# A decoder layer on eight cores: the attention bias added by the vector engine, and the scores of the two key blocks issued apart

## What was changed

Before, PE added the bias to the scores: the bias was split into two bf16 parts (BH, BL), and both were multiplied with an identity matrix into the scores' bank. Now a DVE addition in PSUM adds the bias in f32 (B). The scores of the two key blocks are two calls with a convolution unit between them; they own banks 0 and 1, and 2 and 3, and the convolution uses banks 4 and 5 alone up to step 7. The last product of the attention's norm (`att_N`) is issued one step later. At the end of the mixer, the squares of the convolution, its normed products, the second halves of the output projection and the row sums of the next norm are issued in another grain or place.

```diff
--- before.py
+++ after.py
@@ -275,11 +275,10 @@
         def mk_a_mix(e):
             ns["cuT"] = M.take(e, "cuT_sb", [128, 4, 1152], BF16)
             ns["vaug"] = M.take(e, "vaug_sb", [128, 9, 2, 128], BF16)
+            ns["B"] = M.take(e, "B_sb", [128, 2, 1024], F32)
             ns["uS"] = M.take(e, "uS_sb", [128, 2, 512], F32)
             ns["bS"] = M.take(e, "bS_sb", [128, 2, 512], F32)
             ns["pT"] = M.take(e, "pT_sb", [128, 2, 4, 512], BF16)
-            ns["BH"] = M.take(e, "BH_sb", [128, 2, 1024], BF16)
-            ns["BL"] = M.take(e, "BL_sb", [128, 2, 1024], BF16)
             ns["atmp"] = M.take(e, "atmp_sb", [128, 2, 512], F32)
         overlay(mk_a, mk_a_lead, mk_a_mix)
         rs = [M.take(es, "rs%d_sb" % i, [128, 512], F32) for i in range(3)]
@@ -316,7 +315,7 @@
         hq, ht, T, qT, kT = ns["hq"], ns["ht"], ns["T"], ns["qT"], ns["kT"]
         A, ah, p1b, u2b, u3b, slb, sqb = ns["a"], ns["ah"], ns["p1"], ns["u2"], ns["u3"], ns["sl"], ns["sq"]
         cuT, vaug, uS, bS, pT = ns["cuT"], ns["vaug"], ns["uS"], ns["bS"], ns["pT"]
-        BH, BL, atmp, anf, anb = ns["BH"], ns["BL"], ns["atmp"], ns["anf"], ns["anb"]
+        B, atmp, anf, anb = ns["B"], ns["atmp"], ns["anf"], ns["anb"]
         xh, identf, hsl = ns["xh"], ns["identf"], ns["hsl"]
 
         psall = es.enter_context(nc.psum_tensor("psall", [128, 8, 512], F32))
@@ -1038,11 +1037,10 @@
             kv(0)
             norm_t1()
             qs(0)
-
-            need("bias")
-            S.op("dve", lambda e: e.tensor_copy(out=BH[:], in_=eb[:]), reads=[eb.k()], writes=[BH.k()])
-            S.op("dve", lambda e: e.tensor_tensor(out=eb[:], in0=eb[:], in1=BH[:], op=ALU.subtract), reads=[eb.k(), BH.k()], writes=[eb.k()])
-            S.op("dve", lambda e: e.tensor_copy(out=BL[:], in_=eb[:]), reads=[eb.k()], writes=[BL.k()])
+            for jc in range(2):
+                S.op("dve", lambda e, jc=jc: e.scalar_tensor_tensor(out=B[:, jc, :], in0=eb[:, jc, :], scalar=8.0, in1=mk[:, jc, :],
+                                                                    op0=ALU.mult, op1=ALU.add),
+                     reads=[eb.k(jc), mk.k(jc)], writes=[B.k(jc)])
             if st == 0:
                 kv("h")
             kv(1)
@@ -1054,7 +1052,7 @@
             def cbank(pool):
                 if cwide[0]:
                     return bank6()
-                return bankM() if pool == "M" else bankS()
+                return bankM()
             ub_ = [0, 0]
 
             def conv_uc(i, t, cs):
@@ -1106,44 +1104,38 @@
                 r = next_rs()
                 rstd_of(b, 512, 1.0 / 512, r)
 
-                def cmul(e):
-                    for i in range(4):
-                        col = G_CONVN + i
-                        inst = e.scalar_tensor_tensor(out=mix[:, 4 + i, tsl(t)], in0=conv[:, i, tsl(t)],
-                                                      scalar=gains[:, col:col + 1], in1=r[:], op0=ALU.mult, op1=ALU.mult)
-                    return inst
-                S.op("dve", cmul, reads=[conv.k(slice(None), tsl(t)), r.k(), gains.k()], writes=[mix.k(slice(4, 8), tsl(t))])
+                for i in range(4):
+                    S.op("dve", lambda e, i=i: e.scalar_tensor_tensor(
+                        out=mix[:, 4 + i, tsl(t)], in0=conv[:, i, tsl(t)], scalar=gains[:, G_CONVN + i:G_CONVN + i + 1], in1=r[:],
+                        op0=ALU.mult, op1=ALU.mult),
+                        reads=[conv.k(i, tsl(t)), r.k(), gains.k()], writes=[mix.k(4 + i, tsl(t))])
 
             if st == 0:
                 S.op("act", lambda e: e.activation(out=esink[:, :, 0:1], in_=esink[:, :, 0:1], func=AF.Exp), reads=[esink.k()], writes=[esink.k()])
             att_n = [0]
             pbs = {}
 
-            def att_A(lb):
-                pb = att_n[0] % 2
-                att_n[0] += 1
-                pbs[lb] = pb
+            def att_A(lb, jc):
+                if jc == 0:
+                    pbs[lb] = att_n[0] % 2
+                    att_n[0] += 1
+                pb = pbs[lb]
                 q0 = lb * 128
-                for jc in range(2):
-                    ba = pool_bank["S"] & 2
-                    pool_bank["S"] = (ba + 2) % 4
-                    kcol = (lb + jc) * 128
-
-                    def mms(e, jc=jc, ba=ba, kcol=kcol):
-                        for kv_ in range(2):
-                            b = ba + kv_
-                            e.matmul(ps[b].rearrange("p (c q) -> p c q", c=4), lhsT=kT[kv_ * 64:(kv_ + 1) * 64, kcol:kcol + 128],
-                                     rhs=qT[kv_ * 64:(kv_ + 1) * 64, 0:4, q0:q0 + 128], start=True, stop=False)
-                        for kv_ in range(2):
-                            b = ba + kv_
-                            e.matmul(ps[b], lhsT=identb[:], rhs=BH[:, jc, kv_ * 512:(kv_ + 1) * 512], start=False, stop=False)
-                            inst = e.matmul(ps[b], lhsT=identb[:], rhs=BL[:, jc, kv_ * 512:(kv_ + 1) * 512], start=False, stop=True)
-                        return inst
-                    S.op("pe", mms, reads=[kT.k(slice(kcol, kcol + 128)), qT.k(slice(None), slice(q0, q0 + 128)), BH.k(jc), BL.k(jc), identb.k()],
-                         writes=[PB(ba, ba + 1)])
-                    S.op("act", lambda e, jc=jc, ba=ba: e.activation(out=pT[:, pb, 2 * jc:2 * jc + 2, :], in_=psall[:, ba:ba + 2, :],
-                                                                     func=AF.Exp, scale=0.125),
-                         reads=[PB(ba, ba + 1)], writes=[pT.k(pb, slice(2 * jc, 2 * jc + 2))])
+                ba = 2 * jc
+                kcol = (lb + jc) * 128
+
+                def mms(e):
+                    for kv_ in range(2):
+                        inst = e.matmul(ps[ba + kv_].rearrange("p (c q) -> p c q", c=4), lhsT=kT[kv_ * 64:(kv_ + 1) * 64, kcol:kcol + 128],
+                                        rhs=qT[kv_ * 64:(kv_ + 1) * 64, 0:4, q0:q0 + 128], start=True, stop=True)
+                    return inst
+                S.op("pe", mms, reads=[kT.k(slice(kcol, kcol + 128)), qT.k(slice(None), slice(q0, q0 + 128))], writes=[PB(ba, ba + 1)])
+                S.op("dve", lambda e: e.tensor_tensor(out=psall[:, ba:ba + 2, :], in0=psall[:, ba:ba + 2, :],
+                                                      in1=B[:, jc, :].rearrange("p (a b) -> p a b", a=2), op=ALU.add),
+                     reads=[PB(ba, ba + 1), B.k(jc)], writes=[PB(ba, ba + 1)])
+                S.op("act", lambda e: e.activation(out=pT[:, pb, 2 * jc:2 * jc + 2, :], in_=psall[:, ba:ba + 2, :],
+                                                   func=AF.Exp, scale=0.125),
+                     reads=[PB(ba, ba + 1)], writes=[pT.k(pb, slice(2 * jc, 2 * jc + 2))])
 
             def att_B(lb):
                 pb = pbs[lb]
@@ -1180,6 +1172,10 @@
                 S.op("act", lambda e: e.activation(out=s_[:, 1:2], in_=s_[:, 0:1], func=AF.Ln, scale=1.0 / 512, bias=epst[:, 0:1]),
                      reads=[s_.k(), epst.k()], writes=[s_.k()])
                 S.op("act", lambda e: e.activation(out=s_[:, 2:3], in_=s_[:, 1:2], func=AF.Exp, scale=-0.5), reads=[s_.k()], writes=[s_.k()])
+
+            def att_N(lb):
+                pb = pbs[lb]
+                s_ = sm[pb]
                 S.op("dve", lambda e: e.scalar_tensor_tensor(
                     out=anb[:, pb, :], in0=atmp[:, pb, :], scalar=s_[:, 2:3], in1=gattn[:], op0=ALU.mult, op1=ALU.mult),
                     reads=[atmp.k(pb), s_.k(), gattn.k()], writes=[anb.k(pb)])
@@ -1211,6 +1207,8 @@
 
             def u_by(i, t, last):
                 conv_by(i, t, cs_[i])
+                if i == 3:
+                    conv_norm_A(t)
                 if last:
                     release(1)
             for i in range(4):
@@ -1222,11 +1220,19 @@
             nsteps = nb_ + 2
             ncu = len(units)
             for step in range(nsteps):
+                todo = ((step + 1) * ncu) // nsteps - (step * ncu) // nsteps
                 if step < nb_:
-                    att_A(step)
+                    att_A(step, 0)
                 else:
                     cwide[0] = True
-                for _ in range(((step + 1) * ncu) // nsteps - (step * ncu) // nsteps):
+                for _ in range(todo - todo // 2):
+                    if units:
+                        units.pop(0)()
+                if step < nb_:
+                    att_A(step, 1)
+                if 2 <= step:
+                    att_N(step - 2)
+                for _ in range(todo // 2):
                     if units:
                         units.pop(0)()
                 if 2 <= step:
@@ -1236,8 +1242,6 @@
                 drain(1)
             while units:
                 units.pop(0)()
-            conv_norm_A(0)
-            conv_norm_A(1)
             on = [consume(("m", 6)), consume(("m", 7)), consume(("m", 8))]
             oc = [wchunk(on[o // 3], o % 3) for o in range(8)]
             wb = [0]
@@ -1248,21 +1252,21 @@
                     wst[(t, o)] = wb[0]
```

(27 more changed lines are left out.)

## The computation

```python
x = x + 0.5 * swiglu(rms_norm(x, ffn1_norm), ffn1_w_gate, ffn1_w_up, ffn1_w_down)
h = rms_norm(x, mix_norm)
q, k, v, u, gate_b, gate_c = split(h @ w_in)
scores = q_block @ k_band.T * 64 ** -0.5 + bias          # -inf outside the window
p = exp(scores - m);  denom = sum(p) + exp(sink - m)
attn = (p / denom) @ v_band
conv = gate_b * causal_conv3(gate_c * u, conv_w)
x = x + concat(rms_norm(attn, attn_out_norm), rms_norm(conv, conv_out_norm)) @ w_out
x = x + 0.5 * swiglu(rms_norm(x, ffn2_norm), ffn2_w_gate, ffn2_w_up, ffn2_w_down)
return rms_norm(x, final_norm)
```

## The kernel as it stood

| | before |
|---|---|
| median of 3 runs | 1222.93 us (1222.76 to 1224.3) |
| the profiled execution | 1223.74 us, span of its slowest core 1222.1 us |
| PE busy | 1140.3 us (93%) |
| DVE busy | 735.9 us (60%) |
| ACT busy | 481.5 us (39%) |
| chain that ended last | PE 78%, DVE 7%, DMA 6%, issue 4%, ACT 3% |
| granted TensorE clock, by core | 0.991 to 0.994 |

### One profiled run, no edit

How to read it: one execution, slowest core, us unless ns; L and a number is a source line. 1 busy time by engine, 2 the same in 40 slices (tenths; PEclk the granted TensorE clock), 3 DMA queues, 4 the chain that set the end, 5 groups by cost and what they waited for, 6 DMA issues and landing times.

```text
span 1222.1 us, 18339 instructions; the slowest of 8 cores (1211.1 to 1222.1 us)
## 1 busy us (share of the span) xinstructions
PE 1140.3 (93%) x6012; PEld 525.2 (43%) x6012; DVE 735.9 (60%) x1359; ACT 481.5 (39%) x827; POOL 98.6 (8%) x182
## 2 busy tenths in 40 slices
PE   3999999999998989999998999999999898999995
PEld 0445555445444434444443444444444333444442
DVE  2466658453335686677474778764434577675944
ACT  4344442123344445453415454312344444544112
POOL 1000001010000001011010110101100001010110
PEclk9999999999999999999999999999999999999998
DMA  8544545559111339546264556754921134545553
GB/s 187 106 82 76 82 82 109 86 88 164 32 25 18 53 63 218 99 76 102 48 104 82 106 121 139 138 134 77 171 42 18 18 52 72 102 77 93 78 95 138
DMA packets 36859, 111.63 MB, mean 91 GB/s; under 512 B 3616, under 2 KB 13984, under 8 KB 36000
## 3 DMA queue, kind: packets, MB, share of 16 engines
q0 software_dynamic: 31584, 88.62, 43.7%
q1 hardware_dynamic: 4752, 20.78, 5.0%
q10 hardware_dynamic: 432, 1.07, 0.3%
HBM read 190.67 MB, written 8.39 MB: 163 GB/s over the span
## 4 chain that ended last, share of the span: by engine, by line
PE 78%; DVE 7%; DMA 6%; issue 4%; ACT 3%; DVEq 0%; POOL 0%; SPq 0%; ACTq 0%; POOLq 0%
PE psall L584 37%; PE psall L851 13%; PE psall L984 10%; PE psall L1255 4%; DMA w_sb<-wf 3%; PE psall L814 3%; PE psall L596 2%; PE psall L549 2%; PE psall L707 2%; DMA w_sb<-wm 2%; DVE w_sb L380 1%; DMA x_sb<-xs 1%; PE psall L1139 1%; PE psall L1140 1%; DVE u_sb L515 1%
## 5 line engine op out<-in xcount | busy, mean ns | idle before, releaser
L584 PE MATMUL psall<-hq_sb,w_sb 128*128 128x512 bf16 x1344 | 308.8, 380 | 10.5 <-DMA w_sb<-wf 3.9
L584 PE MATMUL psall<-ht_sb,w_sb 128*128 128x512 bf16 x1008 | 232.7, 379 | 12.9 <-DVE w_sb L380 6.7
L584 PEld LDWEIGHTS psall<-hq_sb,w_sb 128*128 128x128 bf16 x1344 | 129.7, 98 | 175.3 <-issue 25.9
L380 DVE TENSOR_TENSOR w_sb<-w_sb 128x512 bf16<-128x512 bf16 (+1 forms) x480 | 185.8, 414 | 22.9 <-DMA w_sb<-wf 2.2
L515 DVE TENSOR_TENSOR u_sb<-psall,u_sb 128x512 f32<-128x512 f32 x168 | 115.9, 691 | 122.3 <-ACT u_sb L512 105.6
L363 POOL DMA_DIRECT2D w_sb<-wf x148 | 82.8, 560 | 971.8 <-DVE a_sb L526 311.7
L584 PEld LDWEIGHTS psall<-ht_sb,w_sb 128*128 128x128 bf16 x1008 | 95.8, 98 | 135.5 <-issue 26.4
L512 ACT ACTIVATE u_sb<-psall 128x512 f32<-128x512 f32 x168 | 100.3, 597 | 133.7 <-PE psall L584 126.9
L542 ACT ACTIVATE sq_sb<-x_sb 128x512 bf16<-128x512 f32 x112 | 68.0, 627 | 193.5 <-DVE x_sb L718 141.5
L984 PE MATMUL psall<-hq_sb,w_sb 128*128 128x512 bf16 x544 | 126.3, 386 | 6.7 <-DMA w_sb<-wm 3.4
L851 PE MATMUL psall<-a_sb,w_sb 128*128 128x512 bf16 x528 | 122.4, 379 | 2.2 <-DVE x_sb L718 1.7
(11 more groups left out here) (100 smaller groups left out, 881.3 us busy)
## 6 DMA issues: line engine op xcount, KB each, us to landing
w_sb<-wf POOLq DMA_DIRECT2D x128, 512.0 KB, 7.0
w_sb<-wm POOLq DMA_DIRECT2D x16, 768.0 KB, 15.0
outT<-x_sb SPq DMA_DIRECT2D x16, 512.0 KB, 3.8
w_sb<-wf POOLq DMA_DIRECT2D x20, 384.0 KB, 8.3
x_sb<-xs SPq DMA_DIRECT2D x2, 2048.0 KB, 20.3
x_sb<-xs SPq DMA_DIRECT2D x6, 512.0 KB, 14.3
eb_sb<-biasT SPq DMA_DIRECT2D x2, 1024.0 KB, 6.6
mk_sb<-maskT SPq DMA_DIRECT2D x2, 1024.0 KB, 12.1
```

The lines of the kernel that those rows point to most:

```text
L380: S.op("dve", lambda e: e.tensor_tensor(out=w[:, o, 0:c], in0=w[:, i0, 0:c], in1=w[:, i1, 0:c], op=op), reads=[w.k(i0, slice(0, c)), w.k(i ...
L584: inst = e.matmul(ps[b], lhsT=w[:, wi, c * 128:(c + 1) * 128], rhs=h_op(which, c)[0], start=(start and c == 0), stop=(c == 3), skip_group_ ...
```

## Forecast, written ahead of the run

The prediction took TensorE to bound the kernel, with a new DVE and ACT chain setting the pace after the change. Savings in steps 2 to 7, step 0 and the mixer's end made some 5 us per mixer: 1212 us, range 1198 to 1223.

## Timing with the edit

The edit cost 2.2% of the run time.

The kernel became slower: 1248.6 us median (1248.1 to 1251.77, 4 runs) against 1222.85 us before, a ratio of 1.0215 (95% interval 1.0195 to 1.0234). The profiled execution took 1251.77 us.

What follows compares the result with a forecast made beforehand.

Steps and rivals of the forecast that it cites:

- Steps 2 to 7 then take 53 us, where they took 54.8: Each mixer's steps 2 to 7: the new chain's step times come to 53 us, against 54.8 us measured before.
- the other side: Second mixer, shorter old steps without halo units: if banks 4 and 5 hold PE one us more per step, near 1228 us.
- The new chain of 8.3 and 9.4 us for a step: Mixer steps: a DVE and ACT chain sets the pace, about 8.3 us with one convolution unit, 9.4 with two.
- TensorE is nearly always busy and bounds the kernel: Mixer steps: PE is the bound; removing the bias matmuls could at most give 28 us, ending near 1195.
- the 14 us of bias matmuls: Each mixer: 64 bias matmuls, 24.4 us busy, hold PE some 14 us, which become mostly waiting after the change.
- 2 us per mixer for step 0: Step 0 of each mixer: the change gains 2 us there.
- The norm product, one step later in the order: Mixer steps: a 0.8 us link of the new chain, after the second bias addition and before the transposes.
- the feared cost: PSUM banks 4 and 5, shared by all convolution work, might hold PE one more us in each step.
- The mixer's end, forecast at 2 us saved in each: End of each mixer, 3 us without PE work: finer products and later row sums save about 2 us.

## Review

### Why the prediction was wrong

It forecast 1212 us, about 10 us faster, and the kernel took 1248.6 us, 25.7 us slower.

**The main cause.** The pace of the mixer's steps is set by a chain that leaves PE and comes back to it through DVE and ACT: attention product, its scaling on DVE, the norm's square and scale and the exp on ACT, the convolution's copy, a product on DVE, transposes. PE's bias matmuls ran beside that chain. With them taken out of the old kernel and nothing in their place, so that bias and mask were missing from the scores, it took 1226.96 us, 0.24% more than with them. Of the two DVE additions of a step, 1.22 us each, about one lies on the chain (16 us in both mixers): taken out of the changed kernel they are worth 16 to 18 us (1232.69 us without them). Put alone into the old order, in place of the matmuls, they make 1266.33 us of it, 39 us more than that order with no bias work. So the change gave up work that cost nothing in the old order and bought work that costs. The ratios add up so: 0.24% for the matmuls taken away, 0.46% for all other parts of the change together (1.0070 less 1.0024), 1.45% for the additions (1.0215 less 1.0070). The shares hold for this order of taking things away: the same additions cost 3.18% in the old order (1.0342 less 1.0024).

**"Steps 2 to 7 then take 53 us, where they took 54.8": the step that failed.** The forecast set a new chain of 8.3 us for a step with one convolution unit and 9.4 for one with two against the old time of all six steps, and so had them 1.8 us shorter in each mixer. They became 10.8 us longer in the first mixer (54.0 to 64.8) and 9.4 in the second (48.4 to 57.7), 20.2 of the 25.7 us. Two things were wrong in it.
- *The halo units were priced at nothing.* In the first mixer steps 3 and 5 hold one each (two more small projections, a copy and a product, in the same two banks). The old total had them in it, with 13.0 and 10.9 us for these steps; the new sum put the steps at 9.4 and 8.3, and they took 14.5 and 13.5. That is 10.2 of the nearly 12 us by which the sum was short there. PE waited 9.8 us in all for the copies that free the two banks, and its next matmuls came at the lower clock: 16 projection matmuls took 5.26 us, the next 16, with the clock back, 3.56.
- *The saving of the first mixer was carried to the second.* There the old steps, without halo units, took 48.4 us, which is less than the 53 of the forecast's own new chain. The old steps with one unit took 5.8 to 7.3 us, below the 8.3 of that chain, so the chain had to make them longer; they took 8.6 to 9.4. The forecast named this only as the other side, with 1228 us.

**The new chain of 8.3 and 9.4 us for a step: right in kind, and nearly in size.** Steps with one unit and no halo unit took 8.6 to 9.5 us, those with two 9.1 to 10.0; only step 3 of the second mixer, with four projections, took 11.0, as it had before. That a chain through DVE and ACT would set the pace was forecast; what it would cost against the old steps was not.

**"TensorE is nearly always busy and bounds the kernel": the second half was false, for the old kernel too.** PE was busy for 77.5 of 84 us in the first mixer's steps, and the forecast took the 14 us of bias matmuls in each mixer as time for which PE holds the kernel up. Little of that went into its sum (2 us per mixer for step 0), but it is why the old steps looked like PE's work and not like a chain. Steps 0 and 1 together, from the first scores to the product of step 1, took 15.6 us instead of 14.8 in the first mixer, where step 0 has a halo unit, and 11.3 instead of 15.5 in the second. A nearly full engine and a chain of nearly the same length look alike in the busy share. The Trainium skill (Perfetto Trace Analysis, Identifying the Most-Contended Engine) says that the busy share of matmuls is not a good measure of how close a kernel is to its roofline. No run here measures the roofline; what this case shows is that PE, busy for 93% of the span, gave nothing back for 128 matmuls less.

**The clock was not in the sum.** It fell after PE had waited: in the first mixer to 0.50 for 330 to 335 us, after 5 us with 1.56 us of matmuls, and to a mean of 0.88 over the stretch, where it had been 0.98. The Trainium skill (TensorE: Matmul & The Clock Gate, HAM oscillation) says that a PE that waits between bursts is throttled and starts the next burst cold; this trace agrees, with 5.26 against 3.56 us for 16 matmuls. It turns a wait into a longer one: even the old kernel without the bias matmuls ran 40 projection matmuls in 8.91 us that took 7.28 us with them. How much of the 25.7 us the clock alone makes was not measured apart. An estimate: in the two stretches PE's busy time fell by 7.6 us each (77.47 to 69.83 and 74.35 to 66.77), although matmuls of some 14 us each were gone, so the matmuls that stayed took some 6 us more in each mixer; not all of that need lie on the chain.

**The norm product, one step later in the order, was taken as one more link and not as a price.** At its old place PE never had to wait for it: no such wait stands in the list of before. At its new place it stands behind the second addition and the convolution's product, right in front of the transposes that need it, and PE waits 13.1 us for it in each mixer. With the additions left out, putting it back took the kernel from 1232.69 to 1220.11 us. With the additions in place this was not tried.

**Banks 4 and 5 for all convolution work: the feared cost is a gain in the new order.** With the convolution's second products back in the banks of the scores the changed kernel took 1260.08 us, 11.5 us more, because scores and convolution then wait for each other: the scores 8.0 us for the products to leave their banks, the convolution 4.9 us for the exp (first mixer).

**The mixer's end, forecast at 2 us saved in each: right for the output projection, not for the total.** It took 33.5 us where it took 35.4, but the later row sums start the second feed-forward some 3.5 us later behind it; with their old age the kernel took 1248.03 us, the same.

What stays open: the 0.46% of the other parts hold the norm product's place (about 12 us slower) and the banks (about 10 us faster), both measured one at a time on the kernel without additions. With the additions left out and the norm product at its old place the kernel took 0.5% less (1220.11 us) than the old one without its bias matmuls (1226.96), so the banks, the split of the scores and the mixer's end together gain some 6 us; the last two were not measured alone.

### What to carry to other kernels

Before moving work off a busy engine, take it away altogether once and time that: where the time doesn't fall, as here (1226.96 us, 1.0024 of the time with it), a chain of the same length runs beside it, and work added to one of the chain's engines is no longer hidden: here about one of two additions lay on the chain, and 16 to 18 us of their 39 were paid. When a new step's price is set against a measured total, look whether both hold the same work; here the total held the halo units and the price did not, and the shortest old steps lay below the new price. In programs whose engines work in order, look at what an instruction stands behind and who waits for it: a 0.74 us product moved one step later cost some 12 us over 16 blocks. A wait on PE is paid a second time where the clock falls after it.

### What the runs showed that was not expected

The old kernel was slightly faster with 128 more matmuls than without them (ratio 1.0024 for the one without, interval 1.0014 to 1.0034). The matmuls kept PE busy in a stretch where it otherwise waits, with a mean clock of 0.98 and 1.00 in the two mixers' steps against 0.92 and 0.96 without; that the clock alone makes up for their time is likely by these numbers, but was not tested apart. Some 28 us of useless matmuls in the changed kernel cost only 10.6 us. And 32 small DVE additions of 1.22 us in the old order, 39 us of DVE time, came back as 39 us of the kernel's time. That the two agree is chance: about 14 of them lie on the chain (17 us, by 7.9% of 109.0 us and 8.9% of 96.9), and the rest goes with waits for the banks and with a mean clock of 0.83 and 0.86 against 0.92 and 0.96.
